# Gate panels spread over the down projection, the output scaled in two steps, and two moves in TensorE's order

### What is the reference?

```python
u = rms_norm(h, g_mix)
z_lru, z_gate, z_pool = split(u @ w_in)
y_lru = rg_lru(causal_dwconv(z_lru)) * gelu(z_gate)     # two gates, then a linear scan over positions
y_pool = multiscale_pool(z_pool)
h = h + concatenate([y_lru, y_pool]) @ w_out
v = rms_norm(h, g_ffn)
up = causal_dwconv(v @ w_up)
h = h + (gelu(up[..., :D_FF]) * up[..., D_FF:]) @ w_down
q = rms_norm(h, g_ple)
h = h + sigmoid(q @ w_ple_gate + b_ple_gate) * (p @ w_ple_proj)
return rms_norm(h, g_final)
```

### Which lines change?

The order of the panels gets the first four gate panels in between the tiles of the down projection, from the third tile on, and the functions that find a panel's home and what frees it follow that order. ScalarE writes `OUT = H * g_final` tile by tile as tiles of H are done, and VectorE multiplies pairs of tiles by the root in place; the output leaves in four pieces, not five. On TensorE the statistic of chunk 0 stands half a projection tile later, the first gates of chunk 2 one projection tile later and its second gates half a tile later. On VectorE `gate_input(LAST, 1)` stands behind the two gate products `own_gate`. The semaphore `h_scaled` is new.

```diff
@@ -52,6 +52,8 @@
 BANK = 512
 UP_SLOTS = 3
 
+PG_SOON = 2
+
 COLS = {}
 
 
@@ -72,8 +74,9 @@
 PANELS = ([("P", i) for i in range(PIECES)] + [("G", i) for i in range(PIECES)] + [("pp", 0), ("pool",)]
           + [("out", half, i) for half in range(2) for i in range(DT // 2)] + [("pp", 1)]
           + [(name, q) for q in range(FT) for name in ("gate", "val")]
-          + [("down", m, i) for m in range(DT) for i in range(FT // DT)]
-          + [("pg", m) for m in range(DT)])
+          + [key for m in range(DT) for key in [("down", m, i) for i in range(FT // DT)]
+             + ([("pg", m - PG_SOON)] if 0 <= m - PG_SOON < DT // 2 else [])]
+          + [("pg", m) for m in range(DT // 2, DT)])
 AT = {key: n for n, key in enumerate(PANELS)}
 PG_AHEAD = DT // 2
 NATIVE = AT["gate", 0]
@@ -91,8 +94,9 @@
             steps += [("L", 1, 0), ("stat", 0), ("L", 1, 1), ("L", 1, 2), ("stat", 1), ("gates", 0, 0), ("gates", 0, 1),
                       ("L", 1, 3)]
         else:
-            steps += [("L", t, 0), ("stat", t), ("gates", t - 1, 0), ("L", t, 1), ("L", t, 2), ("gates", t - 1, 1),
-                      ("L", t, 3)]
+            steps += [("L", t, 0), ("stat", t)]
+            steps += [("gates", 1, 0), ("L", 2, 1)] if t == 2 else [("L", 3, 1), ("gates", 2, 0)]
+            steps += [("L", t, 2), ("gates", t - 1, 1), ("L", t, 3)]
     steps += [("P", 0), ("gates", CHUNKS - 1, 0)] + [("P", i) for i in range(1, PIECES)] + [("gates", CHUNKS - 1, 1)]
     steps += [("G", i) for i in range(PIECES)]
     steps += [("pool", m) for m in range(GROUPS)] + [("pp", m) for m in range(DT // 2)]
@@ -314,21 +319,30 @@
             return col("ffn", (2 * q + stream) * (FFN_TAPS + 1) + t)
 
         def slot(n):
-            return (n - NATIVE) % RING
+            return (n - NATIVE) % RAW_RING
 
         def ahead(n):
 
-            return AT["pg", 0] <= n < AT["pg", 0] + PG_AHEAD
+            return PANELS[n][0] == "pg" and PANELS[n][1] < PG_AHEAD
+
+        in_ring = [n for n in range(NATIVE, len(PANELS)) if not ahead(n)]
 
         def high(n):
-            return pg_hi[n - AT["pg", 0]] if ahead(n) else whi[slot(n)]
+            return pg_hi[PANELS[n][1]] if ahead(n) else whi[in_ring.index(n) % RING]
 
         def low(n):
-            return pg_lo[n - AT["pg", 0]] if ahead(n) else wlo[slot(n)]
+            return pg_lo[PANELS[n][1]] if ahead(n) else wlo[in_ring.index(n) % RING]
 
         def home_free(n):
 
-            return PANEL_END[n - RING - (PG_AHEAD if n >= AT["pg", 0] else 0)]
+            return PANEL_END[in_ring[in_ring.index(n) - RING]]
+
+        def next_panels(n):
+
+            r = in_ring.index(n) + RING
+            if r >= len(in_ring):
+                return []
+            return list(range(in_ring[r - 1] + 1, in_ring[r] + 1))
 
         def first_x(k):
             return opening[:, DT + 2 * k * CHUNK:DT + (2 * k + 1) * CHUNK]
@@ -374,10 +388,10 @@
 
         LAST = CHUNKS - 1
         TURN = DT // 2
-
-        first_pg = AT["pg", 0]
-        DOWN_PANELS = [[AT["down", m, i] + RING for i in range(FT // DT)] for m in range(DT - 2)]
-        DOWN_PANELS += [list(range(first_pg - 2, first_pg + 3)), list(range(first_pg + 3, first_pg + DT - 1))]
+        OUT_PIECES = [(0, 2), (2, 4), (4, 6), (6, 8)]
+
+        DOWN_PANELS = [[n for i in range(FT // DT) for n in next_panels(AT["down", m, i])] for m in range(DT)]
+        DOWN_PANELS[DT - 1].remove(AT["pg", DT - 1])
         OUT_ORDER = [GROUPS + g for g in range(GROUPS)] + list(range(GROUPS))
 
         block = ctx.enter_context(nc.Block())
@@ -445,11 +459,10 @@
                 whole_panel(n)
             for n in range(NATIVE + RAW_RING, len(PANELS)):
                 panel(n)
-            pieces = [(0, 2), (2, 4), (4, 6), (6, 7), (7, 8)]
-            for begin, end in pieces:
-                sync.wait_ge(out_ready, end)
+            for piece, (begin, end) in enumerate(OUT_PIECES):
+                sync.wait_ge(out_ready, piece + 1)
                 sync.dma_start(out_d[:, begin:end, :], OUT[:, begin:end, :]).then_inc(written, 16)
-            sync.wait_ge(written, 16 * len(pieces))
+            sync.wait_ge(written, 16 * len(OUT_PIECES))
 
         @block.tensor
         def _(pe):
@@ -538,8 +551,9 @@
                     mm = recurrent(0, m, k)
                 step(mm, "L", 0, m)
             projection(1, 0)
+            projection(1, 1, range(DT // 2))
             row_stat(0)
-            projection(1, 1)
+            projection(1, 1, range(DT // 2, DT))
             projection(1, 2)
             row_stat(1)
             gates(0, 0)
@@ -549,11 +563,20 @@
             for t in range(2, CHUNKS):
                 projection(t, 0)
                 row_stat(t)
-                gates(t - 1, 0)
-                projection(t, 1)
+                if t == 2:
+                    gates(t - 1, 0)
+                    projection(t, 1)
+                else:
+                    projection(t, 1)
+                    gates(t - 1, 0)
                 projection(t, 2)
-                gates(t - 1, 1)
-                projection(t, 3)
+                if t == 2:
+                    gates(t - 1, 1)
+                    projection(t, 3)
+                else:
+                    projection(t, 3, range(DT // 2))
+                    gates(t - 1, 1)
+                    projection(t, 3, range(DT // 2, DT))
 
             def by_panel(name, i, first, width):
 
@@ -928,6 +951,11 @@
             def final_square(m):
                 act.wait_ge(h_done, m + 1)
                 a.activation(FSQ[m][:], own(H[:, m, :]), ACT.Square).then_inc(squared, 1)
+                out_scaled(m)
+
+            def out_scaled(m):
+                act.wait_ge(h_done, m + 1)
+                a.activation(OUT[:, m, :], own(H[:, m, :]), ACT.Copy, scale=col("g_final", m)).then_inc(h_scaled, 1)
 
             for m in range(DT):
                 gate_sigmoid(m)
@@ -936,6 +964,7 @@
                 if TURN <= m < DT - 1:
                     final_square(m)
             a.activation(tiny[:, 18:19], eps_t, ACT.Abs_reciprocal_sqrt)
+            out_scaled(DT - 1)
             root(3, 1, OWN)
 
         @block.gpsimd
@@ -1222,10 +1251,10 @@
             for i in range(3):
                 out_panel_low(i)
             recurrence(LAST, 0)
-            gate_input(LAST, 1)
             dve.wait_ge(pe_step, STEP["G", PIECES - 1])
             own_gate(0)
             own_gate(1)
+            gate_input(LAST, 1)
             scan_begun(LAST, 1)
             scan_input(LAST, 1)
             for m in range(GROUPS):
@@ -1358,9 +1387,11 @@
             last = own(H[:, DT - 1, :])
             v.tensor_tensor(FSQ[DT - 1][:], last, last, ALU.mult).then_inc(squared, 1)
             rms(3, 1, OWN)
-            for m in range(DT):
-                v.scalar_tensor_tensor(OUT[:, m, :], own(H[:, m, :]), col("g_final", m), RMS[2][:, 0:OWN],
-                                       ALU.mult, ALU.mult).then_inc(out_ready, 1)
+            dve.wait_ge(h_scaled, DT)
+            for begin, end in OUT_PIECES:
+                piece = OUT[:, begin:end, :]
+                v.tensor_tensor(piece, piece, RMS[2][:, 0:OWN].unsqueeze(1).broadcast_to([P, end - begin, OWN]),
+                                ALU.mult).then_inc(out_ready, 1)
 
 
 def pack_panels(i):
```

More of the change, by code:

```diff
@@ L284, in build @@
                                                         sem("y_hi"))
+        h_scaled = sem("h_scaled")
         x_first_lo, w_begun = sem("x_first_lo"), sem("w_begun")
```

### What does the profiler show before the change?

The page is one execution under the profiler, slowest core; times in us unless marked ns, Lnnn a source line. Parts: engine busy times, 40 slices in busy tenths (PEclk is TensorE's granted clock), DMA queues, the critical chain, the costliest instruction groups (busy, mean ns, idle before and its releaser), DMA issues.

```text
span 442.2 us, 7083 instructions; the slowest of 8 cores (437.5 to 442.2 us)
## 1 busy us (share of the span) xinstructions
PE 424.6 (96%) x2795; PEld 382.9 (87%) x2795; DVE 349.0 (79%) x555; ACT 275.4 (62%) x415; POOL 49.6 (11%) x50
## 2 busy tenths in 40 slices
PE   7998999998999999999999999999999999997992
PEld 5786677784777789999999999999999999997992
DVE  2783977999989999777999889888888655575545
ACT  3667699893097586577677666666666444455532
POOL 0002113227953000000000000000000001000000
PEclk9999999998999999999999999999999999999897
DMA  8999897029534900144555555455555666666002
GB/s 172 329 303 339 245 327 262 1 80 300 190 89 153 302 6 1 47 144 106 169 204 190 182 177 179 173 171 180 182 190 190 203 189 186 191 192 187 0 1 95
DMA packets 20913, 75.50 MB, mean 171 GB/s; under 512 B 2320, under 2 KB 2704, under 8 KB 20624
## 3 DMA queue, kind: packets, MB, share of 16 engines
q1 hardware_dynamic: 20880, 75.05, 53.5%
HBM read 73.99 MB, written 1.05 MB: 170 GB/s over the span
## 4 chain that ended last, share of the span: by engine, by line
PE 58%; DVE 15%; DMA 11%; POOL 6%; SPq 4%; ACT 3%; issue 1%; DVEq 0%; ACTq 0%
PE ps L467 55%; DMA I<-x_rows 4%; POOL X L953 4%; DMA rows<-x_rows 4%; DVE X L1053 3%; DMA raw<-panels 3%; DVE S L1086 2%; POOL xs L961 2%; PE ps L586 2%; SPq L398 1%; SPq L390 1%; DVE I L1077 1%; DVE xlo L1152 1%; DVE I L1064 1%; SPq L413 1%
## 5 line engine op out<-in xcount | busy, mean ns | idle before, releaser
L467 PE MATMUL ps<-Uhi,whi 128*128 128x258 f32 (+1 forms) x416 | 118.3, 284 | 0.0
L467 PE MATMUL ps<-Ulo,whi 128*128 128x258 f32 (+1 forms) x416 | 118.3, 284 | 0.0
L467 PE MATMUL ps<-Uhi,wlo 128*128 128x258 f32 (+1 forms) x416 | 117.8, 283 | 0.0
L996 DVE TENSOR_TENSOR wlo<-raw,whi 128x1024 fp32r<-128x1024 f32 x76 | 90.9, 1221 | 25.9 <-ACT whi L713 25.2
L713 ACT ACTIVATE whi<-raw 128x1024 fp32r<-128x1024 f32 x76 | 79.1, 1052 | 23.6 <-PE ps L467 20.8
L467 PEld LDWEIGHTS ps<-Uhi,wlo 128*128 128x128 f32 x416 | 78.9, 190 | 0.0
L467 PEld LDWEIGHTS ps<-Uhi,whi 128*128 128x128 f32 x416 | 78.8, 189 | 0.1
L467 PEld LDWEIGHTS ps<-Ulo,whi 128*128 128x128 f32 x416 | 78.7, 189 | 0.1
L467 PE MATMUL ps<-Fhi,wlo 128*128 128x256 f32 x192 | 53.8, 280 | 0.0
L467 PE MATMUL ps<-Fhi,whi 128*128 128x256 f32 x192 | 53.6, 279 | 0.0
L467 PE MATMUL ps<-Flo,whi 128*128 128x256 f32 x192 | 53.6, 279 | 0.0
(11 more groups left out here) (161 smaller groups left out, 769.8 us busy)
## 6 DMA issues: line engine op xcount, KB each, us to landing
raw<-panels SPq DMA_DIRECT2D x80, 512.0 KB, 4.3
whole<-panels SPq DMA_DIRECT2D x19, 512.0 KB, 9.7
xraw<-x_chunks SPq DMA_DIRECT2D x12, 512.0 KB, 10.2
opening<-first SPq DMA_DIRECT2D x7, 512.0 KB, 13.5
rows<-x_rows SPq DMA_DIRECT2D x6, 512.0 KB, 17.1
R<-x_rows SPq DMA_DIRECT2D x3, 512.0 KB, 19.5
S<-x_rows SPq DMA_DIRECT2D x3, 512.0 KB, 20.3
xs<-x_own SPq DMA_DIRECT2D x1, 1096.0 KB, 13.7
```

Source lines behind the costliest of these rows:

```text
L467: mm = pe.matmul(out, w, x, start=first and i == 0, stop=last and i == 2)
L996: v.tensor_tensor(low(n)[:], raw[slot(n)][:], f32(high(n)[:]), ALU.subtract).then_inc(panel_lo, 1)
```

### How long did it take before?

| | before |
|---|---|
| median time of 3 runs | 443.04 us |
| the profiled execution: time, span of its slowest core | 444.02 us, 442.2 us |
| spans of the eight cores | 437.5 to 442.2 us |
| busy TensorE, VectorE, ScalarE, GpSimd | 96%, 79%, 62%, 11% |
| busy TensorE, VectorE, ScalarE from 150 to 170 us | 19.76, 19.66, 17.26 us |
| busy TensorE, VectorE, ScalarE from 400 to 411 us | 8.71, 6.88, 6.59 us |
| moved by DMA over the span | 75.50 MB, mean 171 GB/s |

### Did it help?

New time over old: 0.9937, so faster.

The changed kernel takes 440.30 us, the median of 6 runs (439.62 to 440.96), against 442.93 us (442.11 to 444.21) for the kernel before: a ratio of 0.9937 with a 95% interval of 0.9920 to 0.9955. That is 0.6% or 2.6 us faster, clear of the measurement.

A forecast was written before the change was run, and what follows sets the result against it. VectorE and TensorE were taken as limits from about 75 to 165 us, TensorE in the last 40 us. Gains of 0.3 + 2.3 + 0.7 + 0.3 = 3.6 us gave 439.4 us, range 436.2 to 442.6.

The forecast's parts named there:

- the tail: Before the gate tiles: TensorE's 2.3 us wait for the last low tile goes, as splits finish before the down projection ends.
- The clock: Stage behind the last-low-tile wait, granted 0.95 over 21 us: without the gap up to 0.7 us come back.
- The front: Before the output projection: filling two TensorE waits (2.0, 1.8 us) and placing G earlier gains only 0.3 us; chain runs through VectorE.
- The output: At the end: four double-width products take 2.7 us instead of eight in 3.26, last transfer twice as large; 0.3 us saved.
- The way to the other side: Down projection: four panels per tile overrun raw buffers, TensorE waits about 1 us in four tiles; near 446 us; slower 0.07.

### Why was the prediction right, and where it was not?

The forecast was a kernel 3.6 us faster, 439.4 us. It came out faster by 2.6 us, 440.3 us, inside the range. The main cause of the gain is the one named for the tail: TensorE's wait for the last low tile before the gate tiles is gone. With the order of the panels changed alone the kernel took 441.56 us, 1.5 us less, and the stretch from the output projection to the gate tiles took 239.4 us on all eight cores, where it had taken 239.4 to 242.7. The second cause is the moved statistic of chunk 0, which the forecast put, with the moved gates, at 0.3 us: alone it brought 0.9 us.

- **The tail, mechanism right.** The forecast said that VectorE splits a panel before it adds the last tile to H, and that this order makes TensorE wait. With the panels left as they were and only the last splits put behind that addition, the kernel gained about the same (ratio 0.9968, against 0.9965 with the new order of the panels), and no core waited there. The panels landed late on some cores (ScalarE sat 2.30 us for one on core 0), but they were not needed yet; their place in the queue was the whole price.
- **The tail, size wrong.** The forecast counted 2.3 us of wait and up to 0.7 us of clock, 3.0 us, from the slowest core of one execution. The clock was priced too low: a granted clock of 0.95 over 21 us is 1.05 us by itself, and the matmuls just ahead of that stretch had lost some too. In all that core lost 4.1 us: 3.3 us from the output projection to the gate tiles (242.7 against 239.4) and 0.8 us in the 156 matmuls behind. Yet the kernel gained less than the term, and this is the step that failed: what the slowest core lost was taken for what the kernel would gain. The time is a maximum over eight cores. The others waited 0 to 1.9 us, only two of the eight lost clock behind the wait, and core 4, with no wait there at all, had a span of 440.7 us against 442.2. Taking the wait away leaves such cores as the slowest: 1.5 us, half of the term.
- **The clock.** Behind its wait of 2.3 us core 0 of the kernel before was granted 0.50 of the clock from 409.8 to 411.3 us, the lower of the two levels (1.2 and 2.4 GHz): the first small matmuls took 0.77 us in place of 0.43. The 156 matmuls behind them took 19.49 us at a mean of 0.96; with the change they take 18.68 us at 1.00 on every core. The Trainium skill, page "TensorE: Matmul & The Clock Gate", section "What's actually happening", says that the throttled state is the default and that activity releases it; by that rule a filled gap keeps the clock up, and the trace agrees, with 1.00 on all eight cores once the gap is filled.
- **The front, wrong step.** The forecast said that the chain runs through VectorE and that little of the two filled waits, for the statistic of chunk 0 and at the gates of chunk 2, would reach the end: 0.3 us. For the moved gates and the later input product this holds. Alone they measured a ratio of 1.0013 (0.9997 to 1.0030) to the kernel before: the wait of 1.84 us came back as 1.59 us at the gates of the last chunk, and the 1.1 us won by the earlier gate product G turned into a wait of 1.0 us for the low part that VectorE delivers no earlier. For the statistic it fails. The step that failed is that the chain of core 0 was taken for that of all cores. On core 0 it ran through a late transfer of rows there; on five others it ran from the wait for the statistic (2.6 to 3.9 us) straight through TensorE to the second gates of chunk 0, on the last two through VectorE to the same gates, and on all seven the output projection followed 105.3 or 105.4 us after these. The forecast also left the clock out of this wait. It fell behind it on four of the five, which took 14.4 to 15.6 us from the statistic to the first gates of chunk 0, where the one that kept it took 13.0; with the statistic moved no core lost clock there. Moved alone, the statistic brought 0.9 us (0.2 to 1.6).
- **The output.** Forecast: 0.3 us, since four wider products are shorter than eight but the last transfer is larger. VectorE's part fell from 3.26 to 2.50 us; from its last product to the end the mean of the cores rose from 2.8 to 3.4 us, in one execution of each. Alone the new output measured 0.9996 (0.9978 to 1.0014). The term cannot be told from zero, nor from 0.3 us.
- **The way to the other side.** The forecast's strongest case for a slower kernel, four panels per output tile overrunning the four raw buffers, did not come about: they never held TensorE up, which ran 1692 matmuls without a pause.
- **Readings on which no term rests.** The forecast put the addition to H some 4 us behind the end of the down projection; it was 4.7 us (402.9 to 407.6 us). It called TensorE full in the last 40 us but for one wait; of the last 10.2 us it was busy for 2.33. And between 102 and 136 us the chain of the slowest core ran through GpSimd for 27 us, not through VectorE alone.

That the sum came near is in part luck: the tail came out 1.5 us below its term, and the statistic alone 0.6 us above what was given to the whole front. By middle values the single parts (1.5, 0.9, -0.6 and 0.2 us) add up to 2.0 us, against 2.6 us measured; each is known to some 0.6 to 0.8 us only. What stays open is how the rest divides. The panels and the statistic together measured 0.9948 (0.9919 to 0.9976), the whole change 0.9937; whether gates and output add the difference, or nothing, lies within the measurement.

### What carries over to other kernels?

When the time is that of the slowest core, read the waits and the chain of every core before pricing one: a wait that differs between cores is worth what it takes off the maximum, which is less than its length on the worst core, and a wait that stands off the chain of the worst core may set most of the others. The price of a wait includes the clock behind it, which may be lost on some cores and not on others. When a wait behind an in-order engine ends on a transfer, ask first whether that transfer is needed yet; moving it behind the urgent operation in the queue was worth as much here as fetching it earlier. And a filled wait is only a gain if the engine that set it is not what the next wait ends on.

### What did the hardware show that was not expected?

The eight cores run the same program, yet in one execution of the kernel before the wait for the statistic was 1.5 to 3.9 us and the wait for the last low tile 0 to 2.3 us. On four of the cores with the latter the chain goes back to a panel, which landed between 402.2 and 405.3 us. Between two marks with no such wait the stretch repeats to 0.01 us (239.41 or 239.42 us on eight cores).

Behind a wait for the last low tile the clock fell at one price or not at all: in the four kernels that have this wait every core that waited took 20.2 us, or 21.7 to 21.8, from its end to the end of the gate tiles. The length of the wait alone does not say which. In the kernel before it fell after 2.3 and 1.9 us (cores 0 and 7) and not after 1.6 us (core 6). The stages of the gate tiles, core 0 (granted clock behind POOL, 0.96), and then core 6:

```profile
411.40:430.80 19.40, 19.40 (x157) 19.40 (x157) 9.81 (x24) 8.14 (x16) 0.00 (x0) 0.96 0.00 1
...
410.30:428.80 18.50, 18.50 (x157) 18.50 (x156) 10.18 (x25) 8.57 (x17) 0.00 (x0) 1.00 0.00 1
```

These stages hold only half of the price. The chain of core 0 from the end of the wait on:

```profile
409.13 0.63 PE ps L467 x3
409.76 0.77 PE ps L686 x2
410.53 0.85 PE ps L688 x2
411.38 19.49 PE ps L467 x156
```

That is 21.74 us, where core 6 took 20.16: 1.6 us lost. With the statistic moved alone, one core waited 2.2 us and took 21.66 us from there, 1.5 us lost, though its 156 matmuls took only 18.94 us; another waited 2.3 us and took 20.16, as if nothing had happened. At the statistic of the kernel before, a core that waited 3.2 us kept its clock, and one that waited 2.6 us did not.
